# Unread matrix products on TensorE around the mLSTM, the first mixer and the first route of a hybrid backbone step

## The edit

Products whose result nobody reads are put into TensorE's stream at four places: six of 128x512 behind the last transposes of the projection; two of 128x512 behind each of the three steps of mLSTM units 0 and 1 (twelve in all); five in the mixer of tile 0, at steps 1, 11, 12, 13 and 14; and six in the first route, one ahead of each of its steps 0 to 5. Those of the last block write the bank `aP`; step 11 first waits until the attention output has been read. Nothing else is changed.

```diff
                 for t in range(TILES):
                     tile(t, t % 2, first=t == 0, last=t == TILES - 1)
+                pe.wait_ge(s_zd, TILES * 2)
+                for _ in range(6):
+                    pe.matmul(zp[0][:], hT[0][:, 0, :], g.w_in[:, 0, 0:512], start=True, stop=True)
...
                     for k in range(SUBS):
+                        if t == 0 and k in (1, 11, 12, 13, 14):
+                            if k == 11:
+                                pe.wait_ge(s_mixa, 1)
+                            keep_busy()
                         if k == 0:
                             pe.wait_ge(s_q, t * 16 + 16)
...
                     for k in range(steps_of(t)):
+                        if t == 0 and k < TURN:
+                            keep_busy()
                         if k == TURN - 1:
                             turn_x1()
...
+                def keep_busy(n=1):
+
+                    for _ in range(n):
+                        pe.matmul(aP[:], g.ident[:], g.akT[:, 0:512], start=True, stop=True)
...
                         mm.then_inc(s_eP, 1)
+                        if u < 2:
+                            keep_busy(2)
                         yield
...
                         mm.then_inc(s_qk, 1)
+                        if u < 2:
+                            keep_busy(2)
                         yield
...
                             mm.then_inc(s_o, 1)
+                        if u < 2:
+                            keep_busy(2)
                         yield
```

## The program it belongs to

```python
h = modulate(rmsnorm(x, n1), sh1, sc1)
mq, mk, mv, mo, gt, aq, ak, av = split_cols(h @ w_in)
...
m_out = mlstm_mixer(mq, mk, mv, mo, gt, ...)      # both directions, chunkwise, 4 heads of 128
a_out = attn_latent(rope_2d(q), rope_2d(k), v, kc, vc, sink)   # 8 heads of 64, window and cache
mix = jnp.concatenate([m_out, a_out], axis=-1) @ w_out
x = x + g1 * mix
h2 = modulate(rmsnorm(x, n2), sh2, sc2)
x = x + g2 * peer(h2, pwq, psa, psb, pu, pv)
# peer: 8 heads, top 16 of 128 keys on each side, top 16 of the 256 pairs; the rows of
# 128 chosen experts per token are gathered, u . h2, gelu, then the weighted sum of v
```

## Baseline

| | |
|---|---|
| time, median of 3 runs | 3702.76 us (3698.31 to 3704.62) |
| time of the profiled execution | 3705.49 us |
| span of the profiled execution | 3703.4 us |
| TensorE matmuls busy | 2672.4 us (72%) |
| VectorE busy | 2452.9 us (66%) |
| GpSimd busy | 1438.1 us (39%) |
| ScalarE busy | 987.6 us (27%) |
| chain that ended last | DMA 41%, TensorE 22%, VectorE 13% |
| mean granted TensorE clock | 0.856 |
| last transposes of the projection start | 421.11 us |
| first gathers issued | 666.80 us |

### Its profile

How to read it: one execution, slowest core, us unless ns; L and a number is a source line. 1 busy time by engine, 2 the same in 40 slices (tenths; PEclk the granted TensorE clock), 3 DMA queues, 4 the chain that set the end, 5 groups by cost and what they waited for, 6 DMA issues and landing times.

```text
span 3703.4 us, 31090 instructions
## 1 busy us (share of the span) xinstructions
PE 2672.4 (72%) x9770; PEld 1047.3 (28%) x9770; DVE 2452.9 (66%) x5523; ACT 987.6 (27%) x2698; POOL 1438.1 (39%) x1300
## 2 busy tenths in 40 slices
PE   7999888687888888576567557557755755765555
PEld 3455567333333333122122112112211211221111
DVE  3656435776787677657758676685867668586755
ACT  1223333442444343122122121212212221221111
POOL 0110022443454444444444444444444444444443
PEclk9999889899898998798788779768878987997777
DMA  7222436899999999999999999999999999999999
GB/s 297 94 97 93 163 125 202 339 414 425 383 425 400 410 405 395 399 427 424 427 424 422 423 421 426 420 425 415 417 426 422 427 420 424 422 420 427 413 427 381
DMA packets 224540, 1365.12 MB, mean 369 GB/s; under 512 B 25197, under 2 KB 36077, under 8 KB 75893
## 3 DMA queue, kind: packets, MB, share of 16 engines
q0 software_dynamic: 165888, 1208.03, 78.3%
q1 hardware_dynamic: 50992, 134.74, 10.1%
q10 hardware_dynamic: 7492, 20.36, 1.4%
HBM read 1334.05 MB, written 28.99 MB: 368 GB/s over the span
## 4 chain that ended last, share of the span: by engine, by line
DMA 41%; PE 22%; DVE 13%; POOL 4%; issue 4%; ACT 4%; SPq 0%; ACTq 0%; POOLq 0%; DVEq 0%
DMA fx_ring<-arg_uv,fx_eidx 39%; PE fx_acc L1394 12%; DVE fx_ring L1844 7%; POOL fx_ring L1107 4%; PE at_sP L1239 3%; ACT fx_weighted_pick L1540 2%; DMA rt_wq<-arg_w_q 2%; PE at_aP L1201 1%; DVE rt_rest L1706 1%; DVE rt_ab L1708 1%; PE rt_qP L1267 1%; DVE rt_rest L1704 1%; PE at_sP L1267 1%; PE at_sP L1185 1%; ACT fx_gelu L1536 1%
## 5 line engine op out<-in xcount | busy, mean ns | idle before, releaser
L1394 PE MATMUL fx_acc<-fx_ring,fx_weighted_pick 128*64 128x512 f32 x4608 | 1443.3, 759 | 922.6 <-ACT fx_weighted_pick L1540 908.9
L1107 POOL DMA_INDIRECT fx_ring<-arg_uv,fx_eidx x1152 | 1297.8, 1127 | 1676.6 <-PE fx_acc L1394 1485.6
L1844 DVE CUSTOM_DVE_ANT_0 fx_ring<-fx_ring,fx_h 128x1024 f32<-128x1024 f32 x1152 | 1405.7, 1231 | 787.8 <-DMA fx_ring<-arg_uv,fx_eidx 783.6
L1394 PEld LDWEIGHTS fx_acc<-fx_ring,fx_weighted_pick 128*64 128x64 f32 x4608 | 330.6, 160 | 1911.2 <-ACT fx_weighted_pick L1540 1374.9
L1536 ACT ACTIVATE fx_gelu<-fx_dot 128x2 f32<-128x2 f32 x576 | 117.0, 203 | 2117.0 <-DVE fx_dot L1844 2116.2
L424 PE MATMUL in_z<-w_in,in_hT 128*128 128x512 f32 (+1 forms) x864 | 354.9, 569 | 8.9 <-PEq L97 8.9
L1540 ACT ACTIVATE fx_weighted_pick<-fx_weighted_pick,fx_gelu 128x64 f32<-128x64 f32 x1152 | 338.0, 340 | 54.6 <-ACT fx_gelu L1536 1.5
L424 PEld LDWEIGHTS in_z<-w_in,in_hT 128*128 128x128 f32 x864 | 164.6, 193 | 180.6 <-issue 175.2
L1267 PE MATMUL rt_qP<-rt_w_q,rt_h2T 128*128 128x512 f32 x384 | 194.2, 629 | 0.0
L1239 PE MATMUL at_sP<-at_w_out,at_mixT 128*128 128x512 f32 x288 | 135.1, 613 | 0.9 <-DVE at_mixT L1599 0.9
L384 POOL COPY in_turned<-in_heads 128x320 f32<-128x320 f32 x9 | 9.1, 1009 | 322.3 <-DVE in_heads L579 322.3
(11 more groups left out here) (300 smaller groups left out, 2447.3 us busy)
## 6 DMA issues: line engine op xcount, KB each, us to landing
rt_wq<-arg_w_q SPq DMA_DIRECT2D x44, 512.0 KB, 8.0
fx_ring<-arg_uv,fx_eidx POOLq DMA_INDIRECT x1152, 12.7
in_ada_w<-arg_w_ada SPq DMA_DIRECT2D x32, 512.0 KB, 4.2
ml_qkT<-qkT_scratch SPq DMA_DIRECT2D x18, 512.0 KB, 4.2
ada_w<-arg_w_ada SPq DMA_DIRECT2D x8, 1024.0 KB, 13.7
w_in<-arg_w_in SPq DMA_DIRECT2D x16, 512.0 KB, 16.6
rt_w_q<-arg_w_q SPq DMA_DIRECT2D x16, 512.0 KB, 31.6
kv_scratch<-in_kv ACTq DMA_DIRECT2D x9, 768.0 KB, 3.3
```

What stands on the lines that cost most here:

```text
L1107: pool.indirect_dma_start(out=ring[j][:], out_offset=None, in_=io.uv, in_offset=bass.IndirectOffsetOnAxis(ap=eidx[t % 2][:, i:i + 1], axis=0),
L1394: mm = pe.matmul(acc[b][cg * TOKS:(cg + 1) * TOKS, :], wsel[:, i % (2 * FILL), :], ring[i % GROUP][:, D + b * 512:D + (b + 1) * 512], star ...
L1844: dve.tensor_tensor_reduce(out=ring[j][:, 0:D], in0=ring[j][:, 0:D], in1=h2r[t % 2][cg][:], scale=1.0, scalar=0.0, op0=ALU.mult, op1=ALU.a ...
```

## Timing with the edit

About level: a run takes 0.22% more time than it did.

The kernel became slower: 3709.62 us in the median of 19 runs (3699.69 to 3720.06) against 3701.93 us for the kernel before in the same runs (3689.99 to 3712.15), a ratio of 1.0022 with a 95% interval of 1.0013 to 1.0031, or 7.7 us. The profiled execution has a span of 3714.2 us. Its totals hardly move: TensorE busy 2691.1 us where it was 2672.4 us, mean granted clock 0.858 where it was 0.856.

The account below looks back on a forecast made before the run. It took the chain of short steps before the gathers to set when the gather-bound rest starts; 10 to 11 us back against 8 to 9 us added, about 2 us gained, gave 3700.5 us, between 3691 and 3709 us.

Parts of the forecast that it names:

- What bounds the time: Ahead of the first gather: time gained in the chain of short engine steps moves the whole gather-bound rest forward.
- The price of a product: One unread product of TensorE costs 0.88 us at full clock.
- The six behind the projection: Behind the projection: six products take 5.3 us and fit into 6.92 us of idle time, where engines wait for stores.
- The twelve in the units: Units 0 and 1: of 10.6 us some 5 us delay the first scores, mostly taken up by 4.34 us idle.
- The ten later ones: Mixer steps 11 to 14 simply add 3.5 us; of the route's six about 3 us are not hidden.
- The whole price: All unread products, with 2 us for the rest, add 8 to 9 us.
- The clock: First mixer: half clock follows TensorE's idle time; 10 to 11 us expected back, 17 us at most.
- the first low stretch: First mixer, about 13 us of TensorE work from 458.73 us: likely cured, full clock would give back 6 us.
- the first query product: The first query product would gain some 2 us more at full clock.
- the second low stretch: First mixer, 19 us of work from 482.30 us: 9 us back at full clock, but cure less likely.
- The other side: Clock still falls at both waits, products take 1.76 us each on the path: about 3712 us; slower by over 0.2%, 0.12.

## Afterwards

### Why the prediction was wrong

The forecast was 3700.5 us, about 2 us gained, between 3691 and 3709 us, with 0.12 for slower by over 0.2%. Measured were 3709.6 against 3701.9 us, 7.7 us (0.22%) lost.

**The main cause.** The unread products were paid for on the path, and the clock gave nothing in return. From the last transposes of the projection to the first gather the kernel takes 255.9 us where it took 245.7 us. Ten of the products, in mixer steps 11 to 14 and route steps 0 to 5, lengthen their stretch from 33.9 to 39.5 us; alone, without the rest of the change, they make it 39.4 us. The twelve in the first two mLSTM units lengthen theirs, from the start of the last block to the first attention transposes, from 30.4 to 33.5 us; alone, to 33.8 us. And the attention part of the first mixer, where the half clock was to be cured, takes 44.5 us where it took 44.0 us.

**What bounds the time: right, as far as the noise lets it be seen.** The forecast said that time gained ahead of the first gather moves the whole rest forward. From the end of the projection the first gather comes 10.2 us later and the time is 7.7 us longer (4.8 to 11.5 us); with unread products only in the waits of the mixer, the way to the gathers is 11.6 us shorter and the time 10.7 us (5.2 to 14.1 us).

**The price of a product: right.** 0.88 us at full clock was forecast; in the chain that ended last, those at full clock take 0.86 to 1.05 us.

**The six behind the projection: right.** They were to fit into the wait for the stores. Alone they leave the way to the gathers at 245.70 us against 245.69 us.

**The twelve in the units: wrong in size.** About 5 us were to be pushed back and most of that taken up by the 4.34 us of idle time before the first attention transposes. That idle time did shrink to 0.52 us, but 3.1 us were added all the same, and 3.4 us when the twelve ran alone. One execution without them was as long as 33.0 us there (the half clock behind the projection lasted 23.9 us in it, against 13.7 us), so their cost is less firmly known than that of the ten.

**The ten later ones: right.** 3.5 us for the mixer's four and 3 us for the route's six were forecast, 6.5 us together; 3.5 and 2.1 us were measured. The whole price was close as well: its terms (some 0.7 us left of the units, 3.5, 3 and 2 us) add up to about 9 us, a little over the 8 to 9 us that the forecast gave, and outside the attention part 9.7 us were measured.

**The clock: this is the step that failed.** 10 to 11 us were to come back, since the first low stretch, 17.1 us from 454.8 us on, was called likely cured. It was not: it is 17.1 us long in the changed kernel too, from 456.1 us on, and the second keeps its 20.5 us. The 2 us that the first query product was to gain did not come either: its first four records take 3.75 us where they took 3.59 us, and the low stretch there lasts 6.8 us in both kernels. The forecast tied each fall to the idle time of TensorE. For the first that was a misreading: the clock fell 0.4 us after TensorE had stopped, ahead of nearly all of the 4.34 us of waiting, and with that wait all but gone it fell again. Nor did products placed earlier, in the mLSTM units, keep it up in the mixer: alone, they went with 1.00 from 440 to 460 us and 0.55 from 460 to 470 us. What cures the low stretches is a dense run of products in the mixer's own waits. Four at step 1, six half-width ones ahead of step 6 and eight of a quarter ahead of step 7, with none of the change's, shorten the first to 3.4 us, remove the second, hold 1.00 from 460 to 520 us, cut the stretch from 44.0 to 31.7 us and bring the kernel to 3693.7 us against 3704.4 us, a ratio of 0.9974 (0.9962 to 0.9986). The change put one product at step 1 and none at steps 6 and 7.

The Trainium skill, page "TensorE: Matmul & The Clock Gate", section "HAM oscillation — how this bites in real kernels", says that a wait of TensorE for data can take its clock down, so that the work behind the wait starts slow. The traces agree for the second low stretch: the clock fell 2.3 us into the wait before 482.30 us, and with that wait filled it did not fall. For the first they do not show it: in the changed kernel the fall at 456.1 us came with TensorE busy without a break since 440 us, and with the wait filled by four products it came at 455.6 us, 0.6 us after they had begun. So matmuls in the records are not by themselves enough.

**The other side.** The forecast named this outcome, with the clock still falling at both waits, at 3712 us; it deserved more than its 0.12, since none of the change's products stands in the wait before 482.30 us, and only one in that before 458.73 us. Its sum was near for a partly different reason: the ten late products ran at full clock, at 0.86 to 1.05 us each and not at 1.76 us.

Open is how the whole loss of 7.7 us divides in time. The three parts alone measure ratios of 1.0009, 1.0003 and 1.0008, each with an interval of about 0.12% to either side, so the division rests on the stretches of the traces, one execution of each kernel. There the three parts alone add 4.7, 3.5 and 0.0 us on the way to the first gather, 8.2 of the 10.2 us. The one product at step 1 was not run by itself. What makes the clock fall at about 455 us, in the kernel before and in the changed one, stays open.

### What to carry to other kernels

In these runs unread products were worth their place only in the waits directly ahead of the work that runs slowly, and where they filled them. Those that stand between needed products of a busy stretch are paid in full: the four in the output projection cost 3.5 us, at 0.88 us each. Six in the route, where TensorE has small waits, cost 2.1 us. Look at the granted clock of the stretch first: where it is already 1.00, as at mixer steps 11 to 14, there is nothing to gain. Look also at where the clock falls inside a wait, in stretches of 1 us: the fall at 454.8 us came at the start of a wait, and filling that wait made the low stretch short but did not prevent it. Products put far ahead use up the slack in which the useful ones would have been free: with the change's twelve already there, three more at step 1 cost 3.6 us to give back 4.7 us.

### What the runs showed of the hardware that was not expected

- The clock fell while TensorE was busy: at 456.1 us in the changed kernel, during products of the mLSTM's gate rows (4 rows of weights), with no idle time recorded since 440 us. At 442.4 us it had fallen for 3.4 us as well, 0.9 us after two unread products of 512 columns had begun.
- It came back soon while TensorE ran wide unread products without a break: the low stretch from about 455 us on lasted 3.4 us in the kernel with only the mixer's waits filled, whose four products of 512 columns stand there, and 17.1 us in the kernel before; in the changed kernel it lasted 17.1 us too, though TensorE was busy for all but 0.52 us of that time, with one unread product, transposes and products of 64 to 384 columns.
- The same code can get another clock: with only the ten late products, the half clock behind the projection lasted 23.9 us, against 13.7 us in the kernel before, and up to there both have the same program.
